# The recurrence loop of a hybrid encoder trunk: the state's part of a step turned against the triangular inverse

## The chip, the cores and the metric

One core of one Trainium2 chip runs the whole program: two sequences of 512 tokens through two layers. The metric is the device time of one execution in microseconds; the time before is the median of 3 runs. Five engines work in parallel, each with its own instruction list, and wait for each other by semaphores: TensorE (PE in the profile: products), VectorE (DVE), ScalarE (ACT), GpSimd (POOL) and SyncE (SP: loads and stores).

## The reference, cut to what matters

Each layer has a softmax attention group, a gated-delta group and a feed-forward part. The change lies in the gated-delta recurrence alone, which runs in chunks of 64 tokens, for 8 heads and two directions:

```
gc = cumsum(g);  decay = exp(gc_i - gc_j) for i >= j
m    = strict lower part of (k*beta) k^T * decay
u, w = solve (I + m) [u, w] = [v*beta, k*beta*exp(gc)]
attn = (q k^T) * decay;  qg = q*exp(gc);  kg = k*exp(gc_last - gc)
for each chunk:
    v_new = u - w @ state
    o     = qg @ state + attn @ v_new
    state = state*exp(gc_last) + kg^T @ v_new
```

Forward (direction 0) and backward (direction 1) results are summed.

## The kernel before, in words

The two directions' recurrences run side by side in one loop over the 8 chunks (`with e.Fori(0, NCH) as i` on TensorE; the other engines have the same loop unrolled in Python). The loop is entered four times, once per layer and sequence. Eight heads make four pairs; the two heads of a pair lie in partitions 0 to 63 and 64 to 127. So every product is 64x64 and takes one quarter of TensorE's array: from input half h (rows) to output half h or 1-h (columns). A product written as one `matmul` is two instructions on TensorE for this type. 16 instructions, four pairs times two halves times two, make one group of one direction.

The parts of one step of one direction, all products by TensorE into PSUM:

- `first_join`, then levels l = 1 to 5 of a doubling inverse of the triangular system. A level is a ring of four hand-overs. `times_t` (below: the T-product; h into 1-h; line 1502) goes to VectorE's `weigh` (the mask, L1107), then to `join` (h into 1-h at L1516 and h into h at L1519; level 5 has only the latter), then to ScalarE's `next_t` (the `tt` copy, L570), and that to the next T-product. Behind level 5 ScalarE's `final_t` (L576) stores the inverse `tf`, and `first_join` (L1482, L1485) of the next chunk goes to `first_t` (L558).
- `decays` (L1469, h into h): exponents of the next chunk's decays, from GpSimd's `rr`; 8 instructions of 256 columns, where all others but four in `first_join` have 64. ScalarE's `decay_exp` makes `dte` and `grow` of them (L550, L551), VectorE's `decay_matrix` makes `dtm` (L1076), GpSimd's `system` makes the next system of that (L816, L822, L827).
- The state's part: `residue` (L1534, h into 1-h: decayed keys times the state), VectorE's `r` (L1115), `new_v` (L1549, h into 1-h: inverse times `r`), ScalarE's `vn` (L583), `state_add` (L1562, h into h), `output` (L1573, L1575, h into h, 32 instructions), and VectorE's `state_and_out` (L1128 for the state, L1131 or L1134 for the output).
- GpSimd also makes `qg` and `kb` (both L833), `rr` (L791), `mb` (L799) and the scaled state (L849); VectorE makes `at` (L1092) and `kg` (L1101). In the rows `zero<-` is a write to one of at, kb, qg, kg, tf; `tmp` and `sq` hold the state, `vn` and `mtb` of direction 0 and 1.

PSUM: direction d has four banks, BX (decays, residue, new v, state and output share it), BY (T-products, the inverse), and BT and BL (joins). `decays`, `residue`, `new_v` and `state_add` write BX's first half in turn, and each waits until its predecessor there was read.

The order is written by hand. `together(a, b)` first waits for everything that a and b need, then interleaves their instructions pair by pair; TensorE takes groups strictly as they stand in the list. In a step before the change: `decays(0)` with `residue(1)`; then for each level both T-products and both joins. Behind level 1's joins stands `residue(0)` with `decays(1)`, behind level 2's and 3's `new_v(1)` and `new_v(0)`. Level 4's T-products ride with `state_add(1)` and `output(1)`, level 5's with `state_add(0)` and `output(0)`. The two `first_join` end the step.

## Time and profile before

| | us |
|---|---|
| median of 3 runs | 3564.38 (3557.3 to 3568.11) |
| profiled execution | 3566.49 |
| its span, first to last instruction | 3564.6 |
| TensorE busy in it | 3221.5 |
| GpSimd busy | 1570.6 |
| ScalarE busy | 1458.4 |
| VectorE busy | 1036.2 |

The granted TensorE clock is 0.964 of full speed over the span and 1.00 in the windows of the loop. Busy times are unions of instruction spans on one engine, ends of products are modelled, and four quarters of the array count as one engine; so a high share of TensorE says that something ran nearly always, not that the columns were full.

### The profile page before, as it was taken

To read this page: it belongs to the slowest core of one execution; us is meant where nothing else is said; L and a number is where in the kernel's file an instruction comes from. 1 tells how busy PE (TensorE), PEld (TensorE's weight loads), DVE (VectorE), ACT (ScalarE), POOL (GpSimd) and SP (SyncE) were. 2 spreads that over 40 slices of the span, in tenths; PEclk is the share of its full clock that TensorE was granted. 3 is DMA by queue.
4 is the path that set the end of the run, shared out by engine and by line. 5 is a ranking of instruction groups with operands and counts; after the bars stand their busy time and mean duration, and the time that the engine had idled before them with its cause. 6 is when DMAs were issued, how large, how long until landed. Compare 5 with 4: busy or idle time off the path is not lost.

```text
span 3564.6 us, 85802 instructions
## 1 busy us (share of the span) xinstructions
PE 3221.5 (90%) x34464; PEld 2499.3 (70%) x34464; DVE 1036.2 (29%) x1948; ACT 1458.4 (41%) x2241; POOL 1570.6 (44%) x1196
## 2 busy tenths in 40 slices
PE   5987989999987887999998788899999878889997
PEld 4735867887863785888785387688788448768875
DVE  1464531000256452000025545100013654410002
ACT  2455534433245443443234544344323454434432
POOL 3414635554431453555543154455454226355543
PEclk8999999999999998999999899899999989999999
DMA  3200012232320001223221000122232100022223
GB/s 118 81 9 14 1 42 77 94 94 86 99 71 7 7 0 48 91 97 94 86 92 53 12 2 0 59 98 96 85 99 91 33 13 1 12 71 95 99 84 99
DMA packets 63010, 215.09 MB, mean 60 GB/s; under 512 B 7424, under 2 KB 7424, under 8 KB 62720
## 3 DMA queue, kind: packets, MB, share of 16 engines
q1 hardware_dynamic: 61808, 211.02, 18.4%
q10 hardware_dynamic: 1040, 2.10, 0.2%
q8 instruction: 79, 1.29, 0.2%
q14 instruction: 83, 0.68, 0.1%
HBM read 208.90 MB, written 4.19 MB: 60 GB/s over the span
## 4 chain that ended last, share of the span: by engine, by line
issue 43%; PE 25%; POOL 21%; DVE 7%; ACT 2%; POOLq 1%; DMA 1%; DVEq 0%; ACTq 0%; SPq 0%
POOL Wlo L716 15%; POOL A_lo L721 3%; PE psum L1516 3%; PE psum L1502 3%; PE psum L1265 2%; PE psum L1370 2%; PE psum L1266 2%; PE psum L1267 2%; PE psum L1519 2%; PE psum L1343 2%; PE psum L1534 2%; DVE stat L1011 1%; POOL H_lo L721 1%; PE psum L1429 1%; PE psum L1359 1%
## 5 line engine op out<-in xcount | busy, mean ns | idle before, releaser
L716 POOL TENSOR_TENSOR Wlo<-Wraw,Whi 128x1024 fp32r<-128x1024 f32 (+2 forms) x400 | 934.6, 2337 | 1052.8 <-ACT Whi L411 1052.8
L1265 PE MATMUL psum<-H_hi,Whi 128*128 128x512 f32 x2304 | 922.8, 401 | 88.8 <-POOL H_lo L721 64.6
L1266 PE MATMUL psum<-H_lo,Whi 128*128 128x512 f32 x2304 | 909.3, 395 | 0.0
L1267 PE MATMUL psum<-H_hi,Wlo 128*128 128x512 f32 x2304 | 909.3, 395 | 0.0
L411 ACT ACTIVATE Whi<-Wraw 128x1024 fp32r<-128x1024 f32 (+2 forms) x400 | 413.0, 1034 | 1207.3 <-PE psum L1267 1193.6
L1265 PEld LDWEIGHTS psum<-H_hi,Whi 128*128 128x128 f32 x2304 | 439.1, 191 | 211.5 <-POOL H_lo L721 91.8
L1267 PEld LDWEIGHTS psum<-H_hi,Wlo 128*128 128x128 f32 x2304 | 440.2, 191 | 93.7
L1266 PEld LDWEIGHTS psum<-H_lo,Whi 128*128 128x128 f32 x2304 | 440.8, 191 | 92.2 <-issue 3.8
L1214 DVE TENSOR_TENSOR tmp<-SG,psum 128x512 f32<-128x512 f32 x88 | 60.5, 688 | 896.0 <-PE psum L1267 896.0
L1265 PE MATMUL psum<-A_hi,Whi 128*128 128x512 f32 x704 | 278.4, 395 | 1.7 <-POOL Wlo L716 0.8
L1267 PE MATMUL psum<-A_hi,Wlo 128*128 128x512 f32 x704 | 276.3, 392 | 0.0
L1266 PE MATMUL psum<-A_lo,Whi 128*128 128x512 f32 x704 | 275.5, 391 | 0.0
L1198 DVE TENSOR_TENSOR X<-X,psum 128x512 f32 x64 | 44.0, 688 | 644.0 <-PE psum L1267 644.0
L570 ACT ACTIVATE tt<-psum 128x512 f32<-128x512 f32 x256 | 143.1, 595 | 188.5 <-PE psum L1519 186.6
L1519 PE MATMUL psum<-tt,w 64*64 64x64 f32 x5120 | 195.5, 222 | 0.0
L1516 PE MATMUL psum<-w,tt 64*64 64x64 f32 x4096 | 156.0, 221 | 33.4 <-DVE w L1107 29.5
L1107 DVE TENSOR_TENSOR w<-psum,C 128x256 f32<-128x256 f32 x320 | 129.2, 420 | 148.4 <-PE psum L1502 146.6
L1519 PEld LDWEIGHTS psum<-tt,w 64*64 64x64 f32 x5120 | 169.8, 135 | 3.2
L1516 PEld LDWEIGHTS psum<-w,tt 64*64 64x64 f32 x4096 | 138.0, 134 | 45.7 <-issue 43.5
L1265 PEld LDWEIGHTS psum<-A_hi,Whi 128*128 128x128 f32 x704 | 132.2, 188 | 37.7 <-POOL Wlo L716 8.7
L1266 PEld LDWEIGHTS psum<-A_lo,Whi 128*128 128x128 f32 x704 | 132.2, 188 | 29.8 <-issue 1.0
L1267 PEld LDWEIGHTS psum<-A_hi,Wlo 128*128 128x128 f32 x704 | 132.2, 188 | 28.4
(183 smaller groups left out, 4718.6 us busy)
## 6 DMA issues: line engine op xcount, KB each, us to landing
Wraw<-w_gu SPq DMA_DIRECT2D x176, 512.0 KB, 3.3
Wraw<-w_in SPq DMA_DIRECT2D x80, 512.0 KB, 3.3
Wraw<-w_down SPq DMA_DIRECT2D x64, 448.0 KB, 3.3
Wraw<-w_out SPq DMA_DIRECT2D x32, 512.0 KB, 3.3
Wraw<-w_down SPq DMA_DIRECT2D x32, 512.0 KB, 3.5
Wraw<-w_q SPq DMA_DIRECT2D x8, 512.0 KB, 3.3
out<-tmp SPq DMA_DIRECT2D x16, 256.0 KB, 2.1
X<-xT SPq DMA_DIRECT2D x1, 2048.0 KB, 11.7
```

The lines of the kernel that those rows point to most:

```text
L411: e.activation(Whi[:, slot, 0:width], Wraw[:, slot, 0:width], ACT.Copy).then_inc(w_hi, 1)
L570: e.activation(g["tt"][:, :, :], BTL[d], ACT.Copy).then_inc(q["t_ready"], 1)
L716: e.tensor_tensor(Wlo[:, slot, 0:width], Wraw[:, slot, 0:width], Whi[:, slot, 0:width].bitcast(F32), ALU.subtract).then_inc(w_lo, 1)
L721: e.tensor_tensor(dst, tmp[:, parity, :], hi.bitcast(F32), ALU.subtract).then_inc(lo_ready, 1)
L1107: e.tensor_tensor(pairs(g["w"][:, :]), pairs(BY[d][:, 0:SW]), each(c(f"join{d}{l}")), ALU.mult)\
L1265: e.matmul(out_, w[0], a[0], start=first, stop=False)
L1266: e.matmul(out_, w[0], a[1], start=False, stop=False)
L1267: return e.matmul(out_, w[1], a[0], start=False, stop=last)
L1343: e.matmul(bank[2 + j % 2][:, :], RT[0:QK, odd, j * P:(j + 1) * P], tile_of(KH, hp * 2 + odd, slice(0, QK)), start=True, stop=True).then_i ...
L1502: mm = e.matmul(BY[d][HALF[1 - h], block(p)], mt[HALF[h], block(p)], g["tt"][HALF[h], 0, block(p)], start=True, stop=True)
L1516: e.matmul(BT[d][HALF[1 - h], b], g["tt"][HALF[h], 1, b], g["w"][HALF[h], b], start=True, stop=True)
L1519: mm = e.matmul((BL if l < LEVELS - 1 else BY)[d][h, b], g["w"][h, b], g["tt"][h, 1, b], start=True, stop=True)
```

## The change

Per step of the loop, on TensorE:

- `residue` of the next chunk moves from the head of the step (and from behind level 1) to level 5's joins of the step before: `join(0)` rides with `residue(1)`, `join(1)` with `residue(0)`. For the first chunk both stand ahead of the loop.
- Both `new_v` move to the head of the step.
- `decays` are halved: `half` 0 are the four instructions of the first product, 1 those of the second. Level 1's T-products ride with the halves of `decays(1)`, level 2's with those of `decays(0)`. The wait is now for `vn_ready` of the same direction, in front of half 0.
- `state_add(1)`, `state_add(0)` ride with level 3's T-products, `output(1)`, `output(0)` with level 4's. `state_add` gets the wait for `decay_exp` of the next chunk, `residue` and `new_v` lose theirs.

ScalarE: `new_v(1)`, `new_v(0)` and the copies for `mtb` come first in a step, `decay_exp(1)` behind level 1's copies, `decay_exp(0)` behind level 2's. VectorE: both `r` first, `kg` behind level 1's masks, `dtm` and `at` of direction 1 behind level 2's and of direction 0 behind level 3's, the state and output updates behind level 4's masks. GpSimd: both `kb` come ahead of `system`, each `rr` behind the `system` of its direction, both `mb` last; two semaphore increments get a wait.

```diff
@@ -592,6 +592,7 @@
                     first_t(d, 0)
-                for d in range(2):
-                    later_mt(d, 0)
                 for i in range(NCH):
-                    decay_exp(0, i + 1)
+                    new_v(1, i)
+                    new_v(0, i)
+                    for d in range(2):
+                        later_mt(d, i)
                     for d in range(2):
@@ -601,8 +602,6 @@
                         next_t(d, i, 2)
-                    new_v(1, i)
-                    for d in range(2):
-                        next_t(d, i, 3)
-                    new_v(0, i)
-                    for d in range(2):
-                        next_t(d, i, 4)
+                    decay_exp(0, i + 1)
+                    for l in (3, 4):
+                        for d in range(2):
+                            next_t(d, i, l)
                     for d in range(2):
@@ -612,4 +611,2 @@
                             first_t(d, i + 1)
-                        for d in range(2):
-                            later_mt(d, i + 1)
                 new_v(1, NCH)
@@ -785,2 +782,4 @@
                     if m == NCH:
+                        e.wait_ge(q["decay_psum"], c9 + m)
+                        alone(e)
                         e.sem_inc(q["rr_ready"], 1)
@@ -804,2 +803,4 @@
                     if m == NCH:
+                        e.wait_ge(q["b1_psum"], c9 + m)
+                        alone(e)
                         e.sem_inc(q["w0t_ready"], 1)
@@ -875,7 +876,9 @@
                             decayed_q(d, i - 1)
-                    for d in range(2):
-                        decay_rhs(d, i + 2) if i + 2 <= NCH else None
-                    for d in range(2):
-                        system(d, i + 1)
+                    for d in (1, 0):
                         decayed_k(d, i)
+                    for d in (1, 0):
+                        system(d, i + 1)
+                        if i + 2 <= NCH:
+                            decay_rhs(d, i + 2)
+                    for d in (1, 0):
                         if i + 2 < NCH:
@@ -1141,10 +1144,9 @@
                     m = i + 1
-                    residue(1, i)
+                    for d in (1, 0):
+                        residue(d, i)
                     for d in range(2):
                         weigh(d, i, 1)
-                    if m < NCH:
-                        decay_matrix(0, m)
                     if i:
-                        attention(1, i - 1)
-                    residue(0, i)
+                        for d in (1, 0):
+                            decayed_k(d, i - 1)
                     for d in range(2):
@@ -1154,15 +1156,15 @@
                     if i:
-                        decayed_k(1, i - 1)
+                        attention(1, i - 1)
                     for d in range(2):
                         weigh(d, i, 3)
+                    if m < NCH:
+                        decay_matrix(0, m)
                     if i:
-                        decayed_k(0, i - 1)
+                        attention(0, i - 1)
                     for d in range(2):
                         weigh(d, i, 4)
-                    if i:
-                        attention(0, i - 1)
-                    weigh(0, i, 5)
-                    state_and_out(1, i)
-                    weigh(1, i, 5)
-                    state_and_out(0, i)
+                    for d in (1, 0):
+                        state_and_out(d, i)
+                    for d in range(2):
+                        weigh(d, i, 5)
                 for d in (1, 0):
@@ -1456,11 +1458,11 @@
 
-                def decays(d, k9, first=False):
+                def decays(d, k9, half=None):
                     g, q = gdn[d], gs[d]
-                    e.wait_ge(q["rr_ready"], k9 + 1)
-                    if not first:
-                        e.wait_ge(q["decay_exp"], k9)
-                        e.wait_ge(q["r_ready" if d else "o_added"], k9)
+                    if half != 1:
+                        e.wait_ge(q["rr_ready"], k9 + 1)
+                        if half is not None:
+                            e.wait_ge(q["vn_ready"], k9)
 
                     def part(p):
-                        if p % 2:
+                        if p % 2 or (half is not None and p != 2 * half):
                             return
@@ -1524,3 +1526,3 @@
 
-                def residue(d, k9, k10, last=False):
+                def residue(d, k9, k10):
                     g, q = gdn[d], gs[d]
@@ -1529,3 +1531,2 @@
                     e.wait_ge(q["o_added"], k9 + 1)
-                    e.wait_ge(q["decay_exp"], k9 + (1 if d or last else 2))
 
@@ -1539,3 +1540,3 @@
 
-                def new_v(d, k9, last=False):
+                def new_v(d, k9):
                     g, q = gdn[d], gs[d]
@@ -1543,4 +1544,2 @@
                     e.wait_ge(q["tf_ready"], k9 + 1)
-                    if d and not last:
-                        e.wait_ge(q["decay_exp"], k9 + 2)
 
@@ -1554,3 +1553,3 @@
 
-                def state_add(d, k9):
+                def state_add(d, k9, last=False):
                     g, q = gdn[d], gs[d]
@@ -1558,2 +1557,4 @@
                     e.wait_ge(q["kg_ready"], k9 + 1)
+                    if not last:
+                        e.wait_ge(q["decay_exp"], k9 + 2)
 
@@ -1582,3 +1583,3 @@
                 for d in range(2):
-                    together(decays(d, c9, True))
+                    together(decays(d, c9))
                 e.wait_ge(l2_ready, it * 8 + 8)
@@ -1591,2 +1592,6 @@
                     together(first_join(d, c9))
+                c10 = e.snap(it * (NCH + 2))
+                for d in (1, 0):
+                    e.wait_ge(gs[d]["decay_exp"], c9 + 1)
+                    together(residue(d, c9, c10))
                 with e.Fori(0, NCH) as i:
@@ -1594,30 +1599,29 @@
                     k9, k10 = e.snap(it * (NCH + 1) + i), e.snap(it * (NCH + 2) + i)
-                    next9 = e.snap(it * (NCH + 1) + i + 1)
-                    dec0 = decays(0, next9)
-                    together(dec0, residue(1, k9, k10))
+                    next9, next10 = e.snap(it * (NCH + 1) + i + 1), e.snap(it * (NCH + 2) + i + 1)
+                    for d in (1, 0):
+                        together(new_v(d, k9))
                     for l in range(1, LEVELS):
-                        if l == LEVELS - 2:
-                            together(times_t(0, k5, k8, k9, l), state_add(1, k9))
-                            together(times_t(1, k5, k8, k9, l), output(1, k9))
-                        elif l == LEVELS - 1:
-                            together(times_t(0, k5, k8, k9, l), state_add(0, k9))
-                            together(times_t(1, k5, k8, k9, l), output(0, k9))
-                        else:
-                            for d in range(2):
-                                together(times_t(d, k5, k8, k9, l))
                         for d in range(2):
-                            together(join(d, k5, l))
-                        if l == 1:
-                            together(residue(0, k9, k10), decays(1, next9))
-                        elif l < 4:
-                            together(new_v(3 - l, k9))
+                            times = times_t(d, k5, k8, k9, l)
+                            if l < 3:
+                                together(times, decays(2 - l, next9, d))
+                            elif l == 3:
+                                together(times, state_add(1 - d, k9))
+                            elif l == 4:
+                                together(times, output(1 - d, k9))
+                            else:
+                                together(times)
+                        for d in range(2):
+                            joined = join(d, k5, l)
+                            if l < LEVELS - 1:
+                                together(joined)
+                            else:
+                                together(joined, residue(1 - d, next9, next10))
                     for d in range(2):
                         together(first_join(d, next9))
-                k9, k10 = e.snap(it * (NCH + 1) + NCH), e.snap(it * (NCH + 2) + NCH)
-                for d in (1, 0):
-                    together(residue(d, k9, k10, True))
+                k9 = e.snap(it * (NCH + 1) + NCH)
                 for d in (1, 0):
-                    together(new_v(d, k9, True))
+                    together(new_v(d, k9))
                 for d in (1, 0):
-                    together(state_add(d, k9))
+                    together(state_add(d, k9, True))
                     together(output(d, k9))
```

## Rows read from the trace of the kernel before

**Rows 1.** The profile's page: busy times, and shares of the chain that ended last.
```profile
PE 3221.5 (90%) x34464; PEld 2499.3 (70%) x34464; DVE 1036.2 (29%) x1948; ACT 1458.4 (41%) x2241; POOL 1570.6 (44%) x1196
...
issue 43%; PE 25%; POOL 21%; DVE 7%; ACT 2%; POOLq 1%; DMA 1%; DVEq 0%; ACTq 0%; SPq 0%
```

**Rows 2.** Windows: stretch, length, busy of each engine, clock, DMA share, GB/s.
```profile
320.87:468.30 147.43, 128.37 (x5472) 120.46 (x5472) 71.97 (x176) 70.59 (x158) 78.41 (x114) 1.00 0.00 1
...
394.16:411.08 16.92, 15.23 (x664) 14.34 (x665) 9.14 (x22) 8.78 (x21) 10.97 (x17) 1.00 0.00 1
```

**Rows 3.** Waits, window 394.16:411.08: who for whom, total us, times, longest.
```profile
ACT tt L570 <- PE psum L1519: 5.1, 4, 1.5
...
DVE w L1107 <- PE psum L1502: 3.4, 4, 1.4
```

**Rows 4.** Timeline of TensorE, level 3: start, length, what, count.
```profile
400.49 0.40 PE L1549 MATMUL psum<-r,zero 64*64 64x64 f32 x7
...
401.04 0.68 PE L1502 MATMUL psum<-tt,tmp 64*64 64x64 f32 x16
...
402.33 0.27 PE L1516 MATMUL psum<-w,tt 64*64 64x64 f32 x2
...
403.82 0.27 PE L1502 MATMUL psum<-tt,tmp 64*64 64x64 f32 x2
```

**Rows 5.** Timeline of VectorE, one step; in brackets idle time and releaser.
```profile
395.37 0.42 DVE L1115 TENSOR_TENSOR r<-psum,VN 128x256 f32<-128x256 f32 x1 [2.77 <-PE psum L1534]
...
400.22 0.98 DVE L1101 TENSOR_TENSOR zero<-KN,KGS 128x256 f32<-128x256 f32 x1
401.75 0.91 DVE L1107 TENSOR_TENSOR w<-psum,C 128x256 f32<-128x256 f32 x2 [0.55 <-PE psum L1502]
...
405.32 0.42 DVE L1107 TENSOR_TENSOR w<-psum,C 128x256 f32<-128x256 f32 x1 [0.35 <-PE psum L1502]
```

**Rows 6.** Timeline of ScalarE, the same step.
```profile
398.58 0.38 ACT L550 ACTIVATE dte<-psum 128x256 f32<-128x256 f32 x1 [0.47 <-PE psum L1469]
398.86 0.38 ACT L551 ACTIVATE grow<-psum 128x256 f32<-128x256 f32 x1
...
403.08 1.08 ACT L570 ACTIVATE tt<-psum 128x512 f32<-128x512 f32 x2 [1.42 <-PE psum L1519]
404.06 0.38 ACT L583 ACTIVATE tmp<-psum 128x256 f32<-128x256 f32 x1
```

**Rows 7.** Timeline of TensorE, the head of the step.
```profile
394.63 0.22 PE L1534 MATMUL psum<-sq,zero 64*64 64x64 f32 x2
...
394.69 0.34 PE L1502 MATMUL psum<-tt,mta 64*64 64x64 f32 x6
...
394.87 0.38 PE L1469 MATMUL psum<-rr,C 64*64 64x256 f32 x1
394.87 0.93 PE L1502 MATMUL psum<-tt,mta 64*64 64x64 f32 x25
```

**Rows 8.** TensorE: timeline, and line L1575 (ns min/median/max, first to last start).
```profile
404.31 0.27 PE L1502 MATMUL psum<-tt,sq 64*64 64x64 f32 x2
...
L1575 PE MATMUL psum<-zero,sq x16: 218/218/218, 404.5 to 405.3; 64*64 64x64 f32 x16
...
406.73 0.27 PE L1502 MATMUL psum<-tt,tmp 64*64 64x64 f32 x2
...
411.09 0.43 PE L1469 MATMUL psum<-rr,C 64*64 64x256 f32 x2 [0.46 <-issue]
...
411.61 0.34 PE L1502 MATMUL psum<-tt,mta 64*64 64x64 f32 x6
```

**Rows 9.** Timelines of TensorE and ScalarE, last step and what follows the loop.
```profile
457.49 0.27 PE L1502 MATMUL psum<-tt,tmp 64*64 64x64 f32 x2
...
463.16 1.15 PE L1549 MATMUL psum<-r,zero 64*64 64x64 f32 x32 [0.55 <-DVE r L1115]
...
463.88 0.38 ACT L583 ACTIVATE sq<-psum 128x256 f32<-128x256 f32 x1 [3.00 <-PE psum L1549]
```

2 lines of the change are left out of this document (1 added, 1 removed).

## The prediction

> **What bounds the kernel now.** I read the page first: TensorE is busy 90% of the span, but the chain that ended last is 43% "issue" and only 25% TensorE [rows 1], so the share of busy time is not yet a bound. The change touches only the recurrence loop, so I cut the span by step. A middle step takes 16.92 us, the loop of the first pass with what follows it 147.43 [rows 2]; four passes (two layers, two sequences) are 590 us, 17% of the span. Outside the loop nothing moves. TensorE is marked busy for 15.23 us of 16.92, yet inside the step everybody waits for somebody: ScalarE's copies 5.1 us for join products, VectorE's masks 3.4 for T-products [rows 3]. A step is a ring of hand-overs. The next question is whether the columns or the ring set the pace.
>
> Level 3, where nothing else hangs on the ring, answers it [rows 4, 5, 6]. Direction 0's T-product starts at 401.04 (16 instructions, 0.68 with the last one's 0.22, so 0.46 between starts), direction 1's half a microsecond later; VectorE's mask at 401.75 (0.71 after its product began); the join product at 402.33 (0.58); ScalarE's copy at 403.08 (0.75); the next T-product at 403.82 (0.74). A ring is 2.78 us. Of it TensorE needs 0.98 for two T-products and as much for two joins. So the ring is the bound, by 0.8 us a level; there are two gaps, and `new_v` lies in one of them (400.49 to 401.04) at no cost. Five rings are 13.90; the step has 16.92, so 3.02 us are extras, and only these can be won.
>
> T-product starts give them: 394.69 (level 1), 401.04 (3), 403.82 (4), 406.73 (5), 411.61 (1 again) [rows 4, 7, 8]. Levels 1 and 2 take 6.35 together (extra 0.79), level 4 takes 2.91 (0.13), level 5 with the turn of the loop 4.88 (2.10).
>
> **What the change takes away.** (a) The two slots in which `residue` stands with `decays`. Their extra is the 0.79: VectorE gets the residue `r` of level 1 only at 395.37 (that of level 2 as late), ahead of the masks [rows 5], because it waits for the `decays` beside it. The residue's last product starts at 394.64 and lasts 0.22, `decays`' last starts at 394.87 and lasts 0.38, so ends 395.25 [rows 7]: completions are told in the order of issue. After the change `r` is made during the turn, and levels 1 and 2 fall to 2.78 each: -0.79 a step. (b) `decays` ride with the T-products in the two free quarters. A 64-row product from half h into half 1-h and one from h into h use different quarters: beside `decays` 25 instructions of the T-product need 0.93 - 0.22 = 0.71 us, 29 ns each, as alone (16 in 0.46) [rows 4, 7]. A half of `decays` is 4 instructions of 256 columns, two per quarter, 0.21 each, inside the 0.49 of the product: nothing for half 0. Half 1 is issued after three quarters of the product; queued ahead it would start at once, and end 0.06 after the product; direction 1 then lags by 0.55 instead of 0.49. I take that; the other bound, no queuing ahead, is 0.2 more. (c) `residue` rides with the last join, which uses only h into h: nothing.
>
> **What it adds.** (d) Level 1's first T-product now carries `decays(1)`, which waits for `vn_ready` of direction 1 of this very step. Queued behind this wait on TensorE is the whole ring of both directions. `new_v(1)` starts the step; ScalarE's copy starts 0.72 after it (behind the loop: 463.16, 463.88 [rows 9]), takes 0.38, and the hand-over to TensorE is 0.14 to 0.25 (two `tt` copies from 403.08 take 1.08, 0.49 apart, so the first ends at 403.67 and its product starts at 403.82 [rows 4, 6]; the other bound is for one more wait instruction): 1.36 from `new_v(1)` to the first T-product. (e) The turn. First T-product of level 5 at 0; mask 0.71, join 1.29; direction 1 comes at 0.62, its join 1.91; `first_join` 2.39, two groups of 0.46 in which the last instruction starts 0.91 later, at 3.30. Then TensorE idles 0.46 "issue" after the last one's end [rows 8], 0.68 after its start, in front of `decays` + `residue`, a group with seven waits; `new_v` has two. Bounds for the gap: 0.46 as now and 0.1; nearest is a group with few waits, so 0.06 to 0.14. I take 0.28 between the starts where 0.68 stood, so `new_v(1)` at 3.58 and the T-product at 4.94. Now it is 4.88: +0.06. (f) Level 3. `state_add(0)` now rides with direction 1's T-product and waits for `decay_exp(0)` of the next step, which ScalarE does only after both copies of level 2. From direction 0's copy of level 2: what follows both copies comes 0.98 later (403.08, 404.06), 0.06 more for the lag of (b), `grow` 0.28 after `dte` and 0.38 long (398.58, 398.86 [rows 6]), 0.25 to TensorE: 1.95 where 0.49 + 0.74 would do. TensorE issues in order, so direction 0's join, ready at 2.03, starts after that group, at 2.44: level 3 becomes 3.19. Bounds 2.78 and 3.6. (g) Level 4 now carries both `output` groups, 32 instructions each in two quarters. Now the one on direction 1's product (404.31) issues until 405.3, and that product's mask comes 1.01 after it (405.32) instead of 0.71 [rows 5, 8]. With both: second group's h into h quarters free at 0.97, done at 1.88; joins need these quarters, so direction 0's copy at 2.61, next T-product 3.36. Level 4 is 3.36 where 2.91 stood. Level 5 loses its `output` (the join starts 0.58 instead of 0.94 after the mask), which is in (e). Bounds 2.91 and 3.6.
>
> The moved steps of VectorE and GpSimd have cover. VectorE is busy 9.14 of 16.92, GpSimd 10.97 [rows 2]; `decayed_k` on VectorE, 0.98 now [rows 5], falls between the masks of levels 1 and 2, 1.9 us apart, when GpSimd is idle; the second may touch the mask by 0.1. GpSimd's `system(0)` gets its `dtm` at level 3 and has 2.7 us of work; it is due at `first_join`, some 3 us later. `kb`, `qg` and the scaled state are due most of a step after they can start. No DMA queue is moved past, DMA share is 0.00 there [rows 2].
>
> **Sum.** 2.78 + 2.78 + 3.19 + 3.36 + 4.94 = 17.05 a step, +0.13 on 16.92. Seven turns a pass. The entry loses: two residues (0.96) before the loop and `new_v` before the first T-product, +1.45 in all. The end gains: `r` starts 0.55 ahead of 463.16, 5.12 us after the last level's T-product (457.49) [rows 9], behind two state updates and four more VectorE instructions; with the updates a level earlier (two times 0.33 for each direction) it comes at about 4.1: -1.0. So 0.45 + 7 x 0.13 = 1.4 us a pass, +5.4 us in four. The profiled execution took 3566.49 us (span 3564.6), 2.1 above the median of the runs, inside their 3557.3 to 3568.1; +5.4 on the median is 3569.8.
>
> **A page's rule.** The row shows both row halves of one T-product writing one bank at once, 16 instructions in 0.46 us [rows 4]. The Trainium skill (TensorEngine Tiling (Array Packing), Restrictions and Gotchas) says different row tiles can't access the same PSUM bank at the same time; by that rule the riding products would not ride. It is the last rival below; the trace speaks against it. The Trainium skill (TensorE: Matmul & The Clock Gate, The mechanism) says matmuls packed in different tiles end in program order; the row on `r` in (a) agrees, though starts are not in that order (the T-product's 394.69 before `decays`' 394.87).
>
> **Rivals.** *Columns pace the step* (faster): then the two slots of 0.48 go at once, -0.96 a step, 28 x -0.96 + 1.8 = -25 us, 3539. For it: 15.23 of 16.92 busy. Against: 0.8 us of idle columns a level, and modelled ends. *The copy for `decay_exp` is in time* (as now, still no change): level 3 at 2.78, -0.41 a step, 3558. Against: ScalarE's program order. *Direction 1 lags more* (slower, my other side): if the second half of `decays` starts only when three quarters of the product are issued, it ends 0.2 later, in level 1 and again in level 2; the lag goes wholly into the wait of (f), +0.4 a step, with 0.11 for a further wait instruction at (d) or (f) 0.45: 28 x 0.45 = 12.6 on top of 5.4, 3582. It decides from +0.19 a step above my sum (10.7 us in all). *No riding*: four halves of 0.42 and two residues of 0.48 are 2.6 a step on the ring, of which the gaps of 0.3 swallow some; about +1.8, 3617.
>
> **Numbers.** A measurement of this kernel can tell 0.3%, 10.7 us, from no change: 3554 to 3575. Forecast 0.50; columns 0.15; copy in time 0.05; lag 0.25; no riding 0.05. Faster 0.15, within 0.3% 0.55, slower 0.30. The range leaves out the columns' 3539 and the 3617: low 3550 (the low bounds of (e) and (f), 0.29 and 0.41 less a step), high 3588 (the lag with level 4 at its bound).
>
> **What would show it.** The step at 17.05 in the windows; no VectorE `r` between the products and masks of levels 1 and 2; level 3's direction 1 product 1.2 us after direction 0's, right after `grow`; level 4 near 3.4 with two `output` groups back to back; `new_v` after a turn with less "issue". I am wrong if levels 1 and 2 stay above 2.9, if the product of level 3 doesn't follow `grow`, or if the riding T-products stretch beyond 0.5.

## The result, and the profile after

The changed kernel takes 3595.11 us in the median of four runs (3590.12 to 3596.77), the kernel before, beside it, 3565.32 (3557.3 to 3568.11): a ratio of 1.0085, 95% interval 1.0066 to 1.0104. It is slower by 30 us, where 5 were forecast and 3588 was the upper end. The profiled execution took 3594.1 us.

The page of the changed kernel gives busy times and the chain that ended last; their shares stand as in [rows 1], to two per cent. So the page says nothing of the cause; the stretches do. The window of one middle step of the changed kernel, columns as in [rows 2]:

```profile
401.86:419.44 17.58, 15.56 (x664) 13.95 (x665) 8.63 (x22) 9.10 (x21) 10.54 (x16) 1.00 0.00 0
```

A middle step takes 17.58 us instead of 16.92 (17.05 forecast). The levels are read from TensorE's timeline (start, length, what, count, idle before and its releaser): first T-products of direction 0 at each level, and direction 1's of level 3 (409.11).

```profile
401.86 0.27 PE L1504 MATMUL psum<-tt,mta 64*64 64x64 f32 x2
...
404.98 0.27 PE L1504 MATMUL psum<-tt,tmp 64*64 64x64 f32 x2 [0.45 <-ACT tt L570]
...
407.85 0.27 PE L1504 MATMUL psum<-tt,tmp 64*64 64x64 f32 x2 [0.21 <-ACT tt L570]
...
409.11 0.27 PE L1504 MATMUL psum<-tt,sq 64*64 64x64 f32 x2 [0.56 <-ACT grow L551]
...
411.07 0.27 PE L1504 MATMUL psum<-tt,tmp 64*64 64x64 f32 x2
...
414.42 0.27 PE L1504 MATMUL psum<-tt,tmp 64*64 64x64 f32 x2
...
419.44 0.27 PE L1504 MATMUL psum<-tt,mta 64*64 64x64 f32 x2
```

The differences, beside the forecast and beside [rows 4, 7, 8]:

| | level 1 | 2 | 3 | 4 | 5 and turn | step |
|---|---|---|---|---|---|---|
| before | levels 1 and 2: 6.35 | | 2.78 | 2.91 | 4.88 | 16.92 |
| forecast | 2.78 | 2.78 | 3.19 | 3.36 | 4.94 | 17.05 |
| changed | 3.12 | 2.87 | 3.22 | 3.35 | 5.02 | 17.58 |

Levels 3 and 4 came as worked out. Level 1 missed by 0.34, level 2 by 0.09, the turn by 0.08. VectorE's timeline in the same step, the masks `w` of direction 0 (406.38 is direction 1's):

```profile
402.67 0.42 DVE L1110 TENSOR_TENSOR w<-psum,C 128x256 f32<-128x256 f32 x1 [2.67 <-PE psum L1504]
...
405.79 0.42 DVE L1110 TENSOR_TENSOR w<-psum,C 128x256 f32<-128x256 f32 x1 [1.43 <-PE psum L1504]
406.38 0.42 DVE L1110 TENSOR_TENSOR w<-psum,C 128x256 f32<-128x256 f32 x1 [0.17 <-PE psum L1504]
...
408.57 0.42 DVE L1110 TENSOR_TENSOR w<-psum,C 128x256 f32<-128x256 f32 x1 [1.10 <-PE psum L1504]
...
412.08 0.42 DVE L1110 TENSOR_TENSOR w<-psum,C 128x256 f32<-128x256 f32 x1 [0.95 <-PE psum L1504]
```

and ScalarE's, the copies `tt` that open levels 2, 3 and 5, and `grow`:

```profile
403.99 1.19 ACT L570 ACTIVATE tt<-psum 128x512 f32<-128x512 f32 x2 [1.16 <-PE psum L1521]
...
407.11 1.19 ACT L570 ACTIVATE tt<-psum 128x512 f32<-128x512 f32 x2 [1.38 <-PE psum L1521]
...
408.46 0.39 ACT L551 ACTIVATE grow<-psum 128x256 f32<-128x256 f32 x1
...
413.68 1.25 ACT L570 ACTIVATE tt<-psum 128x512 f32<-128x512 f32 x2 [1.93 <-PE psum L1521]
```

Two things stand out. The masks of levels 1 and 2 come 0.81 after their product (401.86 to 402.67, 404.98 to 405.79), that of level 3 0.72 (407.85 to 408.57). And from the copy to the next product it is 0.99 behind level 1 (403.99 to 404.98), 0.74 behind levels 2 and 4 (407.11 to 407.85, 413.68 to 414.42). The first is 0.10 at each of the two levels, the second 0.25 at one.

**The sum over the span.** A pass is counted from the first `first_join` before the loop to the first update behind the last output. Four passes took 596.0 us before and 627.8 after; the rest of the span took 2968.7 and 2964.4. The 31.8 us lie so: entry 6.3 (1.57 a pass), first step of each pass 15.0, second step 4.2, the five steps behind them 13.3, the end -6.9. What a first step takes beyond a middle one had no term in the forecast. First steps, turn included, took 22.3 to 22.7 us before and 25.8 to 26.8 after.

Windows of a first step and of the stretch in it where the granted clock fell, changed kernel; then a first step of the kernel before:

```profile
322.39:348.43 26.04, 19.10 (x666) 16.70 (x668) 5.76 (x14) 9.00 (x20) 10.62 (x16) 0.90 0.02 4
336.40:340.00 3.60, 3.54 (x114) 3.35 (x110) 0.85 (x2) 0.28 (x1) 2.27 (x5) 0.53 0.02 5
```

```profile
321.40:343.95 22.55, 16.43 (x674) 15.07 (x670) 5.48 (x14) 9.57 (x22) 10.61 (x16) 1.00 0.02 4
```

The work is that of any step (666 products); the time goes in pauses in the middle of groups of products, where nothing is waited for ("issue"). TensorE's timeline in the first step, all pauses of more than 1.0 us, changed kernel, then kernel before:

```profile
331.21 0.27 PE L1563 MATMUL psum<-sq,zero 64*64 64x64 f32 x1 [1.45 <-issue]
...
335.94 0.21 PE L1576 MATMUL psum<-zero,sq 64*64 64x64 f32 x1 [1.71 <-issue]
...
345.63 0.51 PE L1487 MATMUL psum<-C,w0t 64*64 64x64 f32 x10 [1.88 <-issue]
```

```profile
330.30 0.33 PE L1502 MATMUL psum<-tt,sq 64*64 64x64 f32 x3 [1.35 <-issue]
...
334.74 0.27 PE L1575 MATMUL psum<-zero,sq 64*64 64x64 f32 x2 [1.61 <-issue]
```

And the DMA queues that carry instructions (packets, MB, share) in the first step of the changed kernel, and below in its middle step:

```profile
q8 instruction: 6, 0.10, 1.6%
```

```profile
q14 instruction: 1, 0.01, 0.1%
```

In the changed kernel q8 moves in the first step of a pass and then not until the loop has ended; the kernel before has one packet more in its second step. The profile doesn't say what q8 carries for whom. That the pauses are TensorE's wait for its instructions is a reading of this coincidence; the padded kernels below test that the place of the code decides. Behind the pauses that ended at 335.94 and 345.63 the granted clock stood near the lower of its levels (1.2 GHz) for a time: 0.53 in the 3.6 us shown.

### The profile page after: what moved, and what is told of

It reads as the page before. It is cut to its first block, busy times and chain, and to the rows that moved or that the text cites. A ratio compares the mean times of both kernels' runs of the same rounds, so it can differ in the third digit from the quotient of the medians.

```text
span 3592.2 us, 85690 instructions
## 1 busy us (share of the span) xinstructions
PE 3240.0 (90%) x34464; PEld 2496.4 (69%) x34464; DVE 1024.2 (29%) x1948; ACT 1468.8 (41%) x2241; POOL 1560.4 (43%) x1196
## 4 chain that ended last, share of the span: by engine, by line
issue 43%; PE 24%; POOL 20%; DVE 7%; ACT 4%; POOLq 1%; DMA 1%; DVEq 0%; ACTq 0%; SPq 0%
POOL Wlo L713 15%; PE psum L1504 4%; POOL A_lo L718 3%; PE psum L1518 2%; PE psum L1267 2%; PE psum L1372 2%; PE psum L1345 2%; PE psum L1269 2%; PE psum L1268 2%; PE psum L1521 2%; ACT tt L570 1%; DVE stat L1014 1%; POOL H_lo L718 1%; PE psum L1548 1%; PE psum L1431 1%
## 5 line engine op out<-in xcount | busy, mean ns | idle before, releaser
L570 ACT ACTIVATE tt<-psum 128x512 f32<-128x512 f32 x256 | 152.2, 597 | 226.5 <-PE psum L1521 224.6
L1521 PE MATMUL psum<-tt,w 64*64 64x64 f32 x5120 | 204.6, 224 | 5.3 <-issue 4.5
L1518 PE MATMUL psum<-w,tt 64*64 64x64 f32 x4096 | 171.4, 225 | 13.9 <-issue 4.8
L1518 PEld LDWEIGHTS psum<-w,tt 64*64 64x64 f32 x4096 | 148.9, 136 | 36.3 <-issue 33.2
```

Source lines behind the costliest of these rows:

```text
L570: e.activation(g["tt"][:, :, :], BTL[d], ACT.Copy).then_inc(q["t_ready"], 1)
L1518: e.matmul(BT[d][HALF[1 - h], b], g["tt"][HALF[h], 1, b], g["w"][HALF[h], b], start=True, stop=True)
L1521: mm = e.matmul((BL if l < LEVELS - 1 else BY)[d][h, b], g["w"][h, b], g["tt"][h, 1, b], start=True, stop=True)
```

## Experiments

Two questions: what in the step costs 0.53 more than the forecast, and why the first step grew. Levels are given as above; "step" is a middle step. All edits are to the changed kernel unless said. A first look of one run cannot tell a few us in the whole time, so verdicts come from the levels.

**e1_no_mtb_wait**: one wait less in front of level 2's product.

```diff
-                    elif l == 2:
-                        e.wait_ge(q["mtb_ready"], k8 + 1)
```

> One wait fewer (mtb_ready) at level 2's T-products, which needs a register of its own; ScalarE's order covers it. Theory 'waits': in the changed kernel level 2's product starts 0.99 us after direction 0's copy where 0.74 is usual, because the wait for the copy is followed by two more wait instructions. Without the mtb wait it starts 0.75 to 0.80 after it, level 1 falls from 3.12 to 2.88, the step from 17.58 to about 17.35. Rival 'riding': the riding decays slow the ring by sharing the array; the step stays at 17.58.

Measured: levels 2.87, 2.88, 3.34, 3.35, 5.03, step 17.47; 3587.5 us beside 3564.0. The chain in order of time from ScalarE's copy to TensorE's next product (start, length, what), the changed kernel first, then e1:

```profile
403.99 0.60 ACT tt L570
404.60 0.38 issue
404.98 0.24 PE psum L1504
```

```profile
402.74 0.61 ACT tt L570
403.35 0.14 issue
403.49 0.24 PE psum L1502
```

The hand-over is 0.75 again. In the changed kernel level 2's product waits for the copy, for `mtb`, for `rr` and for `vn`. All but the copy had been there for long, and yet 0.24 us go by behind the copy's end. It isn't the number of waits: level 3's product waits for four things too (the copy, `vn`, `kg`, `decay_exp`), and its hand-over is 0.74. What TensorE's sequencer does just before the two products shows the difference. Level 2, changed kernel:

```profile
L1499 PEldq ALU_OP  x1: 32/32/32, 404.6 to 404.6; - x1
L1464 PEldq EVENT_SEMAPHORE  x1: 51/51/51, 404.8 to 404.8; - x1
L316 PEldq EVENT_SEMAPHORE  x1: 51/51/51, 404.9 to 404.9; - x1
```

Level 3 of the changed kernel, and level 2 of e1:

```profile
L1559 PEldq EVENT_SEMAPHORE  x1: 51/51/51, 407.2 to 407.2; - x1
L316 PEldq EVENT_SEMAPHORE  x1: 51/51/51, 407.7 to 407.7; - x1
```

```profile
L316 PEldq EVENT_SEMAPHORE  x1: 51/51/51, 403.4 to 403.4; - x1
```

L1499 is the wait for `mtb`; the value that it compares with is a sum of its own, made by the `ALU_OP`. This one starts right at the copy's end, and two semaphore instructions come behind it, at some 0.11 us each. In the other two cases a single one comes behind the copy's end, and the rest was over before (407.2 is ahead of it). So what costs is what stands behind the wait that ends last. e1 takes out the old wait for `mtb` and not the two that the change added, so how the 0.25 would divide between them stays open. Level 3 gave 0.12 of it back.

**e4_half1_first**: half 1 of `decays` starts with the T-product, not after three quarters of it.

```diff
-                        if p % 2 or (half is not None and p != 2 * half):
+                        if half is not None:
+                            if p:
+                                return
+                            p = 2 * half
+                        if p % 2:
                             return
```

> Half 1 of decays is issued after the first pair of the T-product instead of the third. Theory 'completion in order': direction 1's mask at levels 1 and 2 starts 0.92 us after its product because the product's end is told only after decays' end; here 0.81, as for direction 0. The lag into level 3's wait shrinks by 0.1 to 0.2, the step from 17.58 to about 17.4. Rival: the mask waits for something else, 0.92 and 17.58 stay.

Measured: 3.08, 2.87, 3.12, 3.35, 4.92, step 17.34; 3584.0 us. Direction 1's product and mask at level 2:

```profile
405.76 0.22 PE L1508 MATMUL psum<-tt,sq 64*64 64x64 f32 x1
```

```profile
406.54 0.43 DVE L1110 TENSOR_TENSOR w<-psum,C 128x256 f32<-128x256 f32 x1
```

The mask comes 0.78 behind the product, where it stood 0.92 behind it (405.46 to 406.38): what was issued in between did hold it up. The turn's 0.10 shows in the padded kernels below as well, without this edit, so the edit's own gain is 0.14 at most, 0.10 of it at level 3, whose product of direction 1 comes 1.16 instead of 1.26 late.

**e5_vn_behind**: level 1's first half of `decays(1)`, with its wait for `vn_ready`, behind direction 0's T-product.

```diff
+                            if l == 1 and d == 0:
+                                together(times)
+                                together(decays(1, next9, 0))
-                            if l < 3:
+                            elif l < 3:
                                 together(times, decays(2 - l, next9, d))
```

> Level 1's first T-product no longer carries decays(1) half 0; that half stands behind it as a group of its own, so its wait for vn_ready(1) is behind the product. Theory 'waits': from new_v(1) to the T-product 1.00 us where 1.31 stands now; the step from 17.58 to about 17.27. Rival 'riding': nothing moves, or the product's successor (direction 1) takes the 0.3 over and the step stays.

Measured: 2.99, 2.88, 3.31, 3.35, 4.75, step 17.28; 3585.0 us. TensorE's timeline, `new_v` and the T-product of level 1:

```profile
398.56 1.25 PE L1548 MATMUL psum<-r,zero 64*64 64x64 f32 x32
399.60 0.28 PE L1504 MATMUL psum<-tt,mta 64*64 64x64 f32 x3
```

The product comes 1.04 behind `new_v(1)`, where it stood 1.31 behind it (400.55 to 401.86), and the turn gains this 0.27 whole. 1.04 is the time that the 32 instructions of both `new_v` take to be issued.

**e6_state_behind**: `state_add(0)`, with its wait for `decay_exp(0)`, behind level 3's joins.

```diff
-                            elif l == 3:
-                                together(times, state_add(1 - d, k9))
+                            elif l == 3 and d == 0:
+                                together(times, state_add(1, k9))
...
+                        if l == 3:
+                            together(state_add(0, k9))
```

> state_add(0) no longer rides with level 3's T-product of direction 1 but stands behind level 3's joins, in the gap before level 4. Theory 'waits': direction 1's T-product at level 3 comes 0.5 us after direction 0's (now 1.26), level 3 falls from 3.22 to 2.8 to 2.9, the step from 17.58 to 17.1 to 17.2. Rival: the wait for decay_exp(0) only moves to the next group; the step stays within 0.1.

Measured: 3.12, 2.87, 2.78, 3.38, 5.02, step 17.18; 3585.0 us. VectorE's first masks of levels 3 and 4, now 3.11 apart instead of 3.51, of which 0.33 are level 4's own:

```profile
407.31 0.42 DVE L1110 TENSOR_TENSOR w<-psum,C 128x256 f32<-128x256 f32 x1 [1.10 <-PE psum L1504]
...
410.42 0.42 DVE L1110 TENSOR_TENSOR w<-psum,C 128x256 f32<-128x256 f32 x1 [0.70 <-PE psum L1504]
```

Step (f) is settled: the wait is worth the whole of level 3's extra.

**e7_all**: the four edits together, timed.

> Four edits of the changed kernel together: no wait for mtb_ready in level 2; both halves of decays' products start with the T-product (half 1 no longer after three quarters of it); decays(1) half 0 stands behind level 1's direction 0 T-product instead of beside it; state_add(0) stands behind level 3's joins. Theory (the rings of hand-overs set the step, and the four costs are separate): level 1 2.87, level 2 2.87, level 3 2.78 to 2.85, level 4 3.35, turn about 4.70; a middle step of 16.5 to 16.7 where the changed kernel has 17.58 and the kernel before 16.92. The turn's gain (e5) and the gain of half 1 (e4) may overlap, as both shorten the lag of direction 1; then 16.8. But the first step of each pass should stay 3 to 4 us longer than before's 22.5 (25.5 to 26.5), since none of the four edits touches it, so the time should be 3565 to 3576, the same as before or a little slower, although its step is faster. Rival (the first step is longer only because of the same waits): the first step falls to about 23 as well and the time is 3550 to 3558.

Measured: 2.78, 2.88, 2.94, 3.49, 4.74, step 16.84, first steps 26.7 to 27.2; 3573.84 us, ratio 1.0043 (1.0029 to 1.0056). The step is shorter than before's 16.92 and the kernel still slower: the step no longer explains it, the first steps do. But 16.84 is above the 16.6 that the single gains add up to.

**e9_three**: e7 without e4's edit.

> Three of the four edits of e7 together, without half 1 first: no wait for mtb_ready in level 2, decays(1) half 0 behind level 1's T-product, state_add(0) behind level 3's joins. Theory (in e7 both halves of decays stand ahead of direction 1's T-product, which put direction 1 0.83 to 0.85 behind at levels 1 and 2 and cost level 3 0.16 and level 4 0.13): level 1 2.80 to 2.88, level 2 2.88, level 3 2.78 to 2.85, level 4 3.38, turn 4.75; step 16.6 to 16.7 where e7 has 16.84. Rival (the edits themselves exclude one another): level 3 stays at 2.9 to 3.0 and the step at 16.8 or more. First step of a pass 24 to 28, by where the loop's code lies.

Measured: 2.76, 2.88, 2.97, 3.48, 4.67, step 16.77; first steps 26.1 to 27.8; 3566.9 us. The single gains of e1, e5 and e6 (0.11, 0.30, 0.40) add up to it: 17.58 - 0.81 = 16.77, to 0.1 level by level, so the exact match is in part luck. With e5's edit in place, half 1 first is worth nothing (16.84 with it). Level 3's forecast missed: it stays at 2.97. VectorE's first mask of level 1 and TensorE's first product, in e9:

```profile
396.75 0.42 DVE L1110 TENSOR_TENSOR w<-psum,C 128x256 f32<-128x256 f32 x1 [2.21 <-PE psum L1502]
```

```profile
396.05 0.25 PE L1502 MATMUL psum<-tt,mta 64*64 64x64 f32 x2
```

With nothing beside the product the mask comes after 0.70 instead of 0.81.

**pad_after48, pad_before16, pad_after16, pad_after32, pad_before32**: dummy products at the start of TensorE's program, far ahead of the loop. They compute nothing that is used; what they change is where the loop's instructions lie.

```diff
+            for _ in range(48):
+                e.matmul(bank[0][:, 0:64], c("ones"), C[:, 0:64], start=True, stop=True)
             for k in range(KD):
```

> The changed kernel with 48 dummy products (64 columns each, 192 instructions of the array, under 3 us of work, in front of the loop over the layers) at the start of TensorE's program, so that its recurrence loop stands at the same place as in the kernel before, counted modulo 256 instructions. Theory A (the long first step of each pass comes from fetching the loop's code, and where the body lies against the fetched blocks of 256 instructions decides how many stalls fall on the ring): the first step of a pass falls from 25.8 to 26.8 toward 22.5 to 24, and the time by 8 to 14 us net. Theory B (the stalls are as many because the body issues its products in larger groups, wherever it lies): the first step stays at 25 to 27 and the time within 5 us of 3594 (the dummy products cost at most 3).

> The kernel before with 16 dummy products (64 instructions of the array) at the start of TensorE's program, which moves its recurrence loop by as many instructions as the two residue groups, now ahead of the loop, move it in the changed kernel. Theory A (place of the loop against blocks of 256 instructions): its first steps rise from 22.5 toward 25 to 26, the time by 8 to 14 us, and the middle steps stay at 16.92. Theory B (the stalls follow from the body's order): the first steps stay at 22.3 to 22.7 and the time within 3 us of the kernel before.

> The changed kernel with 16 dummy products ahead (64 instructions of the array). Place theory: the first steps of the four passes agree within 1.5 us and lie somewhere from 22 to 27, different from 26.3; middle steps 17.55 to 17.65. Body theory: 25.5 to 27 as without them.

> The changed kernel with 32 dummy products ahead (128 instructions). Place theory: first steps different again from those with 0, 16 and 48, in 22 to 27; the mean over the four places is within 1 us of the kernel before's mean over its places plus the 0.66 of a middle step. Body theory: 25.5 to 27.

> The kernel before with 32 dummy products ahead (128 instructions). Place theory: first steps between 22 and 26 and not 22.5; middle steps 16.87 to 16.95. If they are near 25 again, the kernel before stood at a good place and half of the changed kernel's loss in the first step was that place.

Measured, in us; "rest" is the span without the four passes:

| dummies | body | first steps of the four passes | mean | middle step | rest | time |
|---|---|---|---|---|---|---|
| 0 | before | 22.3 to 22.7 | 22.5 | 16.92 | 2968.7 | 3566.5 |
| 16 | before | 24.8 to 25.2 | 25.0 | 16.87 | 2957.9 | 3564.8 |
| 32 | before | 23.0 to 24.4 | 23.6 | 16.87 | 2971.9 | 3573.2 |
| 0 | changed | 25.8 to 26.8 | 26.3 | 17.58 | 2964.4 | 3594.1 |
| 16 | changed | 24.0 to 24.7 | 24.3 | 17.48 | 2964.0 | 3581.7 |
| 32 | changed | 19.9 to 21.9 | 21.0 | 17.50 | 2974.2 | 3578.6 |
| 48 | changed | 23.0 to 24.1 | 23.5 | 17.60 | 2967.4 | 3584.7 |

The window of the first step with 32 dummies, changed body, columns as above, and the longest of the three pauses in it that TensorE's timeline puts down to "issue"; then the longest of the kernel before with 16:

```profile
328.40:348.30 19.90, 16.18 (x665) 14.11 (x666) 5.76 (x14) 8.90 (x21) 10.57 (x16) 1.00 0.02 5
```

```profile
333.91 0.27 PE L1520 MATMUL psum<-w,tt 64*64 64x64 f32 x2 [0.59 <-issue]
```

```profile
328.75 0.27 PE L1551 MATMUL psum<-r,zero 64*64 64x64 f32 x1 [2.01 <-issue]
```

The same body spans 5.3 us in its first step by place alone, the other 2.5, and the two ranges overlap. Means over the places are 23.7 (before) and 23.8 (changed), but the changed kernel's best place, 32, has no partner among those of the kernel before. The expectations count places modulo 256 instructions and put the changed loop 64 further on (one dummy is four instructions). By that count its rows 48, 0 and 16 stand where 0, 16 and 32 of the kernel before do: 23.5, 26.3 and 24.3 beside 22.5, 25.0 and 23.6. At equal place the changed first step is 1.0 longer on the mean, of which 0.66 is what any step lost. The other 2.7 of the 3.75 us are place. The kernel before stood at the best of its three places, the changed one at the worst of its four. Over four passes the place alone is worth 10 us to the one body and 21 us to the other, and it belongs to neither.

The rest of the span differs as well, from 2957.9 to 2974.2. Whether that is place isn't shown: the kernel before, unpadded, took from 3554.0 to 3570.7 us in its runs beside these experiments. So the cost of the change is best read from the four passes alone, the span without the rest. At the three equal places they grew by 19.6, 22.8 and 16.4 us, about 20 us on the mean, where the kernels as they are differ by 31.8.

Not all forecasts held: the time of pad_before16 didn't rise by 8 to 14 us, since its rest was the shortest in the table; the middle steps of pad_after16 are 0.07 below their range, and the first steps of pad_after32 lie below theirs.

**e9_three_32, e9_three_32_timed**: e9's body with 32 dummies.

> e9_three with 32 dummy products (128 instructions of the array, 64 columns each, under 2 us) at the start of TensorE's program: the loop moves by half a block of 256 instructions. Theory A (where the loop's code lies against the fetched blocks decides how many stalls of its first walk fall on the ring): the first step differs from that of e9_three by 1.5 to 4 us in one sense, all four passes alike, and middle steps stay within 0.1. Theory B (chance from run to run): the four passes differ from each other as much as from e9_three's.

> The kernel of e9_three_32 again, timed. From its profile: first steps 20.9 to 23.2 where the kernel before has 22.3 to 22.7, six steps of 16.79 instead of 16.92, entry 3.25 instead of 2.05, end 21.18 instead of 22.94; a pass of 147.3 against 149.0, so 7 us less in all: 3552 to 3558 beside 3560, a ratio of 0.998 (0.9965 to 1.000). Rival (what the loop gains is lost elsewhere by the shifted code): 1.000 to 1.002.

Measured: first steps 20.9 to 23.2 and 20.9 to 22.6 (26.1 to 27.8 without dummies), with means of 22.1 and 22.0, so the place gives the same again in a second execution; step 16.77 to 16.80; 3559.3, then timed 3557.09 (12 runs) beside 3560.88 (17 runs), ratio 0.9985 (0.9977 to 0.9994). This version is faster than the kernel before at the place where that one stands, by 0.15%, half of what was taken as the least that counts; part of it is place.

**e8_output_back, e10_four**: `output(0)` back at level 5; in e10 on top of e9.

```diff
-                            elif l == 4:
+                            elif (l, d) in ((4, 0), (5, 1)):
                                 together(times, output(1 - d, k9))
```

> The changed kernel with output(0) back beside level 5's T-product of direction 1 (level 4 carries output(1) alone). Theory (the two output groups together hold up level 4's join by in-order use of the array's quarters, 3.35 instead of 2.91, and alone at level 5 the group costs what it cost before): level 4 falls from 3.35 to 2.91, the turn rises from 5.02 to 5.2 to 5.4 (the join of level 5 started 0.36 later beside this group in the kernel before); a middle step of 17.4 to 17.5 where the changed kernel has 17.58. Rival (the turn hides it): the turn stays at 5.02 and the step is 17.15. First steps of a pass may move by 2 us either way, as the instructions ahead of them move.

> e9_three with output(0) back at level 5. From the two runs beside it: level 4 2.91 instead of 3.38, the turn 4.75 plus what e8_output_back shows (0.2 to 0.4): a step of 16.45 to 16.6. Rival: with a short lag in level 4 the turn pays all of it (5.2) and the step is 16.7. First step of a pass 24 to 28.

Measured: e8 3.12, 2.87, 3.22, 3.07, 6.72, step 19.00, 3623.6 us; e10 2.76, 2.88, 2.97, 3.21, 6.33, step 18.15, 3608.4 us. Both expectations missed, the turn for a reason of the experiment's own. VectorE's timeline of e8:

```profile
...
415.80 0.42 DVE L1131 TENSOR_TENSOR tmp<-tmp,psum 128x256 f32<-128x256 f32 x1 [2.19 <-PE psum L1576]
...
416.47 0.74 DVE L1110 TENSOR_TENSOR w<-psum,C 128x256 f32<-128x256 f32 x2
```

In the changed program the update of direction 0 stands ahead of level 5's masks, and now it waits 2.19 for the moved `output(0)`, with the masks `w` queued behind it. So it isn't TensorE alone that decides whether `output` can move.

Level 4 lies ahead of this, behind levels 1 to 3 as they were, and it does speak on (g). It fell by 0.28 in e8 (3.35 to 3.07) and by 0.27 in e10 (3.48 to 3.21), though not to the 2.91 expected. First T-products of levels 4 and 5 in e8, and the mask between them:

```profile
410.98 0.27 PE L1504 MATMUL psum<-tt,tmp 64*64 64x64 f32 x2
...
414.05 0.27 PE L1504 MATMUL psum<-tt,tmp 64*64 64x64 f32 x2 [0.27 <-ACT tt L570]
```

```profile
411.99 0.96 DVE L1110 TENSOR_TENSOR w<-psum,C 128x256 f32<-128x256 f32 x2 [0.95 <-PE psum L1504]
```

The mask still comes 1.01 behind its product, with `output(1)` beside it, but from the mask to the next product it is 2.06, where it was 2.34 with `output(0)` in level 4.

**e11_output_behind**: the same group behind level 4's joins.

```diff
-                            elif l == 4:
-                                together(times, output(1 - d, k9))
+                            elif l == 4 and d == 0:
+                                together(times, output(1, k9))
...
+                        if l == 4:
+                            together(output(0, k9))
```

> The changed kernel with output(0) moved from beside level 4's T-product of direction 1 to behind level 4's joins. Theory (two output groups side by side hold up the join of level 4 through their use of the quarters): level 4 falls from 3.35 to 2.90 to 3.05, with direction 1 at most 0.5 behind at level 5; the other levels as they are, the turn up by 0 to 0.15 if VectorE's output update comes late to level 5's first mask; a step of 17.1 to 17.3 where the changed kernel has 17.58. Rival (level 4 is long because direction 1 comes 1.26 late out of level 3): level 4 stays at 3.3 and the step at 17.5.

Measured: 3.12, 2.87, 3.22, 3.35, 5.30, step 17.87; 3591.2 us. VectorE's timeline:

```profile
410.58 0.96 DVE L1110 TENSOR_TENSOR w<-psum,C 128x256 f32<-128x256 f32 x2 [0.95 <-PE psum L1504]
...
413.36 0.42 DVE L1131 TENSOR_TENSOR tmp<-tmp,psum 128x256 f32<-128x256 f32 x1 [1.16 <-PE psum L1576]
...
414.03 0.41 DVE L1110 TENSOR_TENSOR w<-psum,C 128x256 f32<-128x256 f32 x1
```

Level 4 has the number of the rival, but not its mechanism: in e6 direction 1 comes only 0.59 late into level 3 and level 4 is 3.38 all the same. It takes two parts. Direction 0's mask comes 1.0 behind its product, with or without `output(0)` (409.57 to 410.58 here; 411.07 to 412.08 above): `output(1)` on its own T-product costs 0.3, as it did on direction 1's in [rows 5, 8]. From the mask to level 5's product it was 2.34 (412.08 to 414.42) and is 2.35 (410.58 to 412.93): what `output(0)` cost the joins it now costs the product behind it, and e8 shows it as 0.28. And the mask of level 5 stands behind its update (414.03, 1.10 behind the product): the turn pays 0.28.

**e12_four_32, e12_four_16**: e9 with e11's edit, at two places.

> e9_three_32 with output(0) behind level 4's joins too. Theory: level 4 3.48 falls to 3.0 to 3.15, the step from 16.78 to 16.3 to 16.5; over 24 steps 7 to 11 us; with the first step between 21 and 24 by place, 3546 to 3554 beside 3560, a ratio of 0.996 to 0.998. Rival (the step of three is already held by something else, direction 1's lag of 0.9): step 16.7, 3555 to 3558.

> The same with 16 dummy products instead of 32: middle steps the same within 0.1, first steps anywhere between 21 and 27 and the same in the four passes within 1.5 us; the time follows them, 3546 to 3575.

Measured: 2.76, 2.88, 2.97, 3.45, 5.05, step 17.12 in both; first steps 20.6 to 22.9 and 23.4 to 25.4; 3569.90 us (ratio 1.0034, 1.0022 to 1.0046) and 3576.8. Both step forecasts missed: as in e11 the move loses 0.3 a step. The bodies are the same and the first steps 2.4 apart on the mean: place again.

## Why the prediction was wrong

The side was right only as "a little slower", and the size was missed by 25 us. Two steps of it failed. The sum took every turn of a pass at the length of a middle one, and the first turn's extra went from 5.6 to 8.7 us a pass, most of it by the place of the code. And the step itself was held too cheap, 0.13 more where 0.66 came: the hand-over into level 2 was taken at level 3's price, half 0 of `decays` at nothing. By its steps:

- (a) Held in what it removed: no `r` stands between products and masks of levels 1 and 2. The 0.79 it promised shrank to 0.36 (6.35 to 5.99).
- (b) Failed in size. Half 0 is not free: the mask comes 0.10 later at each of two levels, though the products start as close together as forecast. In e9, with half 0 of `decays(1)` behind the T-product, level 1's mask comes after 0.70 and the level takes 2.76. What was weighed was the room in the quarters; what counts is when VectorE gets the product, and [rows 7] had the pattern that (a) used. Direction 1's mask came 0.92 behind its product (405.46 to 406.38), and 0.78 in e4.
- The failed step of level 1: the prediction weighed one more wait instruction at (d) and (f), at 0.11, and nothing at level 2's product, which had the wait for `mtb` with a sum of its own and got two new ones, `rr_ready` and `vn_ready`. It was priced by level 3's 0.74 and took 0.99. The 0.25 of the 0.34 go when the wait for `mtb` goes (e1).
- (c) Held within what can be told: the turn is 0.08 over the forecast, and 0.10 of it comes and goes with the place.
- (d) Held: 1.31 where 1.36 was worked out; without the wait it is 1.04 (e5). (e) Nearly: 5.02 for 4.94; `new_v` followed `first_join` by 0.35, not 0.28.
- (f) Held: 3.22 for 3.19, direction 1's product at 409.11, 0.26 behind `grow`'s end (408.85); e6 takes it away.
- (g) Held in size, 3.35 for 3.36, and the copy came 2.61 behind the product (411.07 to 413.68) as worked out; the parts are those of e8 and e11: 0.30 for the mask beside `output(1)`, 0.28 for `output(0)`.
- Entry +1.57 for +1.45. The end gained 1.73, not 1.0.
- The item that no step had: the sum took seven turns a pass at the middle step's length and said "outside the loop nothing moves". In [rows 2] the pass of 147.43 us holds one step of 22.55; that excess of 5.6 us was there to be seen, and it was taken as fixed. In the changed kernel it became 8.2 to 9.2. At equal place it would have grown by 0.3 beyond what any step lost; the rest is place, and nothing in the rows told which place would be good.

In the sum: step 0.66 instead of 0.13 gives 28 x 0.53 = 15 us over the forecast; the first steps' excess beyond that is 4 x (3.75 - 0.66) = 12, the second steps' 4 x 0.39 = 2, the end gives 3 back. 5 + 15 + 12 + 2 - 3 = 31, with the entry's 0.5 the 31.8 measured; the rest of the span gave 4 back.

Of the rivals, "direction 1 lags more" gave 3582 and is nearest: its price per step (+0.45) was about right, its cause (the lag) mostly wrong, since e4, which brings direction 1's masks forward, gives back 0.14 at most. At equal place the passes grew by about 20 us, near this rival's 18; that would have been a number met by luck, not its mechanism. "No riding" fell: 16 instructions of a T-product with `decays` beside it start within 0.46 us, and the step is 17.58, not 18.7. The Trainium skill (TensorEngine Tiling (Array Packing), Restrictions and Gotchas) says that different row tiles can't access the same PSUM bank at the same time; the trace doesn't agree, since both row halves of each T-product write one bank within these 0.46 us.

## What to carry to other kernels

At a hand-over, look at what the sequencer still has to do behind the wait that ends last: a wait for something long there, with a sum of its own, took 0.25 us here in every middle step, while four waits elsewhere took nothing. When a group rides beside another, ask when the reader of its result starts, not only when the columns are free. And keep the first walk through a long unrolled loop apart from the others: its time depends on where the code lies, so a comparison below some 0.6% (21 us of 3580 here) needs both bodies at several and the same places, and an experiment that moves an instruction on one engine needs the other engines' orders read first (e8).

## What the runs showed of the hardware

- The first walk of a loop body of some 1,330 TensorE instructions (665 loads, 664 products in a step) costs 3.5 (pad_after32) to 10.2 us (e7) over a later one, on the mean of four passes, in pauses of up to 2.7 us (pad_before32) without any wait. By place alone one body's first step went from 26.3 to 21.0. That instructions come late is the likely reading, with q8 moving just then; how far ahead they come, and why 32 dummies are the best place for the changed bodies, stays open.
- In the first steps above the granted clock was 0.53 in the 3.6 us behind a pause of 1.71 us, and 1.00 over the first step with 32 dummies, whose pauses are short. But a pause of this size doesn't always bring the clock down. With 48 dummies the first step of the first pass holds one of 2.08 us, and the clock is 1.00 in it, as in the other three passes. So some pauses are paid twice and others not; the first steps with 48 dummies are 5.9 us over a middle one at the full granted clock. Their first window, and the pause:

```profile
331.51:355.59 24.08, 16.16 (x664) 14.20 (x665) 5.91 (x14) 9.13 (x21) 10.54 (x16) 1.00 0.02 4
```

```profile
353.80 0.28 PE L1489 MATMUL psum<-C,w0t 64*64 64x64 f32 x3 [2.08 <-issue]
```

- From ScalarE's copy to the product it was 0.99 us with an `ALU_OP` and two semaphore instructions of TensorE's sequencer behind the copy's end, and 0.74 to 0.75 with one semaphore instruction, whether the product had one wait (level 5), three (e1) or four (level 3). The two instructions more took some 0.11 to 0.13 us each.
- Middle steps, too, move by 0.05 to 0.12 us with the place of the code (16.87 or 16.92; 17.48 to 17.60).
